# Output and FFN weights cast once to bf16 copies in DRAM, and loaded from there by another queue

### Which function is being tuned?

```python
for layer in range(2):
    hn = rmsnorm(h, norm_mix_g[layer])
    proj = hn @ in_w                                  # layer 0: S5 and SSD; layer 1: retention and GLA
    mix = jnp.concatenate([mixer_a(proj), mixer_b(proj)], axis=-1) @ out_w
    h = h + mix
    hn = rmsnorm(h, norm_ffn_g[layer])
    h = h + (jax.nn.silu(hn @ w_gate) * (hn @ w_up)) @ w_down
return rmsnorm(h, final_norm_g)
# D_MODEL 1024, FFN_HIDDEN 2816, out_w 1536x1024 in layer 0 and 2048x1024 in layer 1
```

### What was edited?

Four DRAM tensors in bf16 are added. In `project_xbc`, the last projection of layer 0, GpSimd's queue is given 19 casting copies from DRAM to DRAM, for layer 0, behind the loads of that projection's own weights. Layer 1's 19 copies are given to the same queue in layer 0's woven stage, one in every eight units. `f_stream` loads its tiles from the copies, without a cast, on the SP queue, which also carries the mixer's loads; SP waits for the layer's copies ahead of the first tile.

```diff
+def weight_copies(C, layer):
+
+    I, out = C.I, []
+    for src, dst in ((I[f"p_out{layer}"], C.bf[f"p_out{layer}"]), (I["p_gu"][layer], C.bf["p_gu"][layer]),
+                     (I["p_dn"][layer], C.bf["p_dn"][layer])):
+        n = src.shape[0] // 4
+        for i in range(n):
+            out.append((dst[4 * i:4 * i + 4].rearrange("u p f -> (u p) f"), src[4 * i:4 * i + 4].rearrange("u p f -> (u p) f")))
+    return out
@@
+    C.bf = {n: C.dram("b" + n[1:], SPEC[n], BF16) for n in ("p_out0", "p_out1", "p_gu", "p_dn")}
+    C.copied = [C.event(f"weights_copied{i}", dma=True, sw=True) for i in range(2)]
@@ project_xbc, pool()
+        for dst, src in weight_copies(C, 0):
+            nc.gpsimd.dma_start(out=dst, in_=src).then_inc(*C.copied[0].inc())
@@ f_stream
-    w_in = C.slots("f_w_in", R, sw=True)
+    w_in = C.slots("f_w_in", R)
...
-    Wo, Wg, Wd = I[p_out], I["p_gu"][layer], I["p_dn"][layer]
+    Wo, Wg, Wd = C.bf[p_out], C.bf["p_gu"][layer], C.bf["p_dn"][layer]
+    copies = weight_copies(C, 1) if layer == 0 else []
@@ load(n)
         if n >= R:
-            g.wait_ge(*f_mm.at(n - R))
-        g.dma_start(out=ring[n % R][:, 0:k, :].rearrange("p k f -> p (k f)"), in_=src).then_inc(*w_in[n % R].inc())
+            nc.sync.wait_ge(*f_mm.at(n - R))
+        nc.sync.dma_start(out=ring[n % R][:, 0:k, :].rearrange("p k f -> p (k f)"), in_=src).then_inc(*w_in[n % R].inc())
@@ pool()
-        for n in range(R - 1):
-            load(n)
+        n = 0
...
-                n = b * UNITS + u + R - 1
-                if n < total:
-                    load(n)
+                if u % 8 == 4 and n < len(copies):
+                    g.dma_start(out=copies[n][0], in_=copies[n][1]).then_inc(*C.copied[1].inc())
+                    n += 1
                 yield
@@ sp()
+        nc.sync.wait_ge(*C.copied[layer].now())
+        for n in range(R - 1):
+            load(n)
...
                 mix_load(b, u)
+                n = b * UNITS + u + R - 1
+                if n < total:
+                    load(n)
                 yield
```

### What does the profiler show before the change?

The page is one execution under the profiler, slowest core; times in us unless marked ns, Lnnn a source line. Parts: engine busy times, 40 slices in busy tenths (PEclk is TensorE's granted clock), DMA queues, the critical chain, the costliest instruction groups (busy, mean ns, idle before and its releaser), DMA issues.

```text
span 3192.3 us, 36684 instructions; the slowest of 8 cores (3157.9 to 3192.3 us)
## 1 busy us (share of the span) xinstructions
PE 2213.4 (69%) x11750; PEld 1051.2 (33%) x11940; DVE 1341.2 (42%) x1956; ACT 836.5 (26%) x1212; POOL 818.6 (26%) x1005
## 2 busy tenths in 40 slices
PE   4565660343489898989526667697748989889873
PEld 3231220332134343434212222243323544444332
DVE  4113556686755454521443333211154434253224
ACT  3132431011234352411210034212233323132112
POOL 0000004130545343422012420002234435343210
PEclk7787775566589999999768887798858999999985
DMA  3213101001289887879201231343338989889852
GB/s 107 43 52 44 41 24 38 2 15 29 60 132 156 134 148 133 135 122 153 49 13 30 48 59 45 85 116 81 95 103 145 179 153 178 141 154 149 126 95 106
DMA packets 258856, 296.77 MB, mean 93 GB/s; under 512 B 112704, under 2 KB 169536, under 8 KB 258416
## 3 DMA queue, kind: packets, MB, share of 16 engines
q0 software_dynamic: 120080, 187.28, 37.9%
q1 hardware_dynamic: 138592, 107.15, 11.3%
HBM read 429.55 MB, written 52.04 MB: 151 GB/s over the span
## 4 chain that ended last, share of the span: by engine, by line
PE 28%; DVE 8%; DMA 5%; ACT 3%; POOL 3%; issue 3%; SPq 1%; DVEq 0%; ACTq 0%; POOLq 0%; PEldq 0%
PE f_ps L1303 9%; PE pv L2256 7%; PE f_ps L1316 4%; PE f_ps L1290 3%; DMA a_V<-d_V 2%; POOL r L1959 1%; DMA wn<-od_in_w 1%; DMA wv<-od_in_w 1%; SPq L2354 1%; PE pn L1988 1%; PE pl L2117 1%; PE ftp L355 1%; DVE r L2011 1%; DVE fyn L368 1%; DVE bc L2180 1%
## 5 line engine op out<-in xcount | busy, mean ns | idle before, releaser
L1303 PE MATMUL f_ps<-f_hn,f_w 128*128 128x512 bf16 x2746 | 637.7, 386 | 68.4 <-DVE f_hn L1386 63.9
L1303 PEld LDWEIGHTS f_ps<-f_hn,f_w 128*128 128x128 bf16 x2816 | 274.6, 99 | 390.0 <-issue 89.9
L1316 PE MATMUL f_ps<-f_aT,f_w 128*128 128x512 bf16 x1376 | 310.3, 381 | 2.6 <-DMA f_w<-p_dn 0.8
L1245 POOL DMA_DIRECT2D f_w<-p_gu x352 | 189.9, 540 | 451.9 <-PE f_ps L1303 376.7
L1370 DVE TENSOR_TENSOR f_aT<-f_sg,f_ps 128x512 bf16<-128x512 f32 x176 | 121.1, 688 | 374.9 <-PE f_ps L1303 339.0
L2256 PE MATMUL pv<-wv,hnT 128*128 128x512 bf16 x1003 | 229.9, 390 | 44.8 <-DMA wv<-od_in_w 43.5
L1346 ACT ACTIVATE f_sg<-f_ps 128x512 f32<-128x512 f32 x176 | 105.1, 597 | 329.6 <-PE f_ps L1303 329.1
L1316 PEld LDWEIGHTS f_ps<-f_aT,f_w 128*128 128x128 bf16 x1408 | 136.9, 98 | 163.0 <-issue 5.7
L1988 PE MATMUL pn<-hnT,wn 128*128 128x512 bf16 x249 | 72.8, 439 | 135.0 <-POOL wsw L1968 134.3
L2256 PEld LDWEIGHTS pv<-wv,hnT 128*128 128x128 bf16 x1024 | 102.1, 100 | 172.2 <-issue 57.9
L641 PE MATMUL px<-hnT,wx 128*128 128x512 bf16 x373 | 125.0, 491 | 42.4 <-ACT xr L664 22.4
(11 more groups left out here) (358 smaller groups left out, 3629.7 us busy)
## 6 DMA issues: line engine op xcount, KB each, us to landing
f_w<-p_gu POOLq DMA_DIRECT2D x352, 256.0 KB, 5.8
f_w<-p_dn POOLq DMA_DIRECT2D x128, 352.0 KB, 10.4
f_w<-p_out POOLq DMA_DIRECT2D x64, 256.0 KB, 6.2
f_w<-p_out POOLq DMA_DIRECT2D x64, 192.0 KB, 4.6
xt<-x SPq DMA_DIRECT2D x16, 512.0 KB, 4.8
wv<-od_in_w POOLq DMA_DIRECT2D x8, 1024.0 KB, 10.5
d_V<-vs SPq DMA_DIRECT2D x64, 128.0 KB, 1.7
d_G<-vs SPq DMA_DIRECT2D x64, 128.0 KB, 1.7
```

What stands on the lines that cost most here:

```text
L1245: g.dma_start(out=ring[n % R][:, 0:k, :].rearrange("p k f -> p (k f)"), in_=src).then_inc(*w_in[n % R].inc())
L1303: ins = t_.matmul(ps[m % 3][:], w[:, k, :], hn[:, k, :], start=(k == 0), stop=(k == KT - 1))
L1316: ins = t_.matmul(ps[(dt_ + 2) % 3][:], w[:, k, :], aT[:, f, :], start=(f == 0), stop=(f == FT - 1))
```

### How long did it take before?

| | |
|---|---|
| time, median of 3 | 3217.59 us (3194.24 to 3330.91) |
| span of the profiled execution, slowest core | 3192.3 us |
| TensorE busy | 2213.4 us (69%) |
| VectorE busy | 1341.2 us (42%) |
| ScalarE busy | 836.5 us (26%) |
| GpSimd busy | 818.6 us (26%) |
| weight tiles loaded (`f_w`) | 352 of 256 KB (gate, up), 128 of 352 KB (down), 64 of 256 KB and 64 of 192 KB (output) |
| issue to landing, median | 5.8 us, 10.4 us, 6.2 us and 4.6 us |
| HBM read, written | 429.55 MB, 52.04 MB |

### What was expected?

The prediction took TensorE to set the pace in the woven stretches, where the change acts most. Its terms summed as 3217 - 15 + 5, about 3207 us, with a range of 3150 to 3265 us.

### Faster or slower?

Run time went up by 6.2%.

| | before | after |
|---|---|---|
| time, median | 3215.8 us | 3405.8 us (3401.33 to 3407.26) |
| ratio to before, 95% interval | | 1.0621 (1.0573 to 1.0669) |
| span of the profiled execution | 3192.3 us | 3399.3 us |
| HBM read, written | 429.55 MB, 52.04 MB | 345.67 MB, 93.98 MB |
| GpSimd busy | 818.6 us | 500.7 us |

The kernel is slower by 190 us. These are medians of the eight cores, in us, for the stages that moved and for the second woven stage; the others agree within about 2 us.

What follows compares the result with a forecast made beforehand.

Steps and rivals of the forecast that it cites:

- no real change: Whole kernel: a time within 2% of before, given 0.81; faster by over 2% 0.10, slower by over 2% 0.09.
- The projection's stores there get slower, 0 to 15 us: Layer 0's last projection: the first 19 copies slow its stores by 0 to 15 us.
- 132 us of engines that were 0.22 busy: From 235 us on: the first 19 copies, 20.4 MB, hold the DMA engines, 0.22 busy before, for about 132 us.
- the casting loads' average rate: Casting queue before: 187.28 MB in 37.9% of the span, about 155 GB/s.
- The rival: Projection: first copies hold GpSimd or queue beyond it, half of 132 us on the path, about 3285 us; no separate chance.
- The other 19 copies were said to find room: First woven stretch: its plain loads leave room for the other 19 copies; no loss counted.
- TensorE was not waiting for the tile loads: Woven stretches: TensorE sets the pace, waiting 0.8 us for a weight tile between 2400 and 3090 us.
- The SP queue's order: SP waits for a ring slot ahead of mixer loads, but these are asked for early, so nothing is counted.
- some 360 forecast: GpSimd: 672 loads of about 540 ns removed, some 360 us of an engine that is not the bound.
- The 5 to 20 us: GpSimd's mixer work no longer queues behind weight loads: 5 to 20 us gained from TensorE's small waits.
- not by 250: Whole kernel: DMA work falls by 1083 - 565 - 270, about 250 us, nearly all off the path.

### Why was the prediction wrong?

The forecast was no real change, 3207 us with a range of 3150 to 3265; measured were 3405.8 us, 1.0621 of before.

**The main cause.** The 19 casting copies issued in the convolution's projection, in packets of up to 32 KB, held up the packets of every other transfer on the same DMA engines: an engine gives the two queues one packet each in turn. The bias of the convolution, 1536 packets of 4 bytes and the last of five such loads, landed 203.1 us after its issue and not 14.9, and the core computed nothing until then. The stage took 451.2 us and not 265.5, 186 of some 219 us that the stages lost. Cutting the same copies into 2 KB packets brought it to 307.7 us, 8 KB packets to 419.6 us; issuing them as 2 KB packets once the convolution's weights had landed brought it to 269.5 us, and the whole kernel to 1.0058 of before.

**The step that failed.** "The projection's stores there get slower, 0 to 15 us" was the term for these 19 copies; 186 us was measured. It counted bytes against idle capacity, 132 us of engines that were 0.22 busy, and looked only at the stores. The capacity was there: with the copies issued later and in small packets the engines were full for some 200 us and the stage lost 4 us. What counted was the number of packets that the other transfers have, and the time of one copy packet. About 137 packets of 4 bytes an engine were left when the projection's own weights were in, against 46 copy packets of up to 4.8 us: the numbers had to sit out all the copies. The stores would have stalled as well. With the copies in large packets issued after the bias, they held ScalarE 104 us. The copies themselves ran at some 108 GB/s written and took about 190 us, not 132: the casting loads' average rate was taken for them.

**The rival.** The account named as most strongly against the forecast was that the first copies hold GpSimd or its queue beyond the projection, with half of 132 us on the path, about 3285 us. It named the right place, but another mechanism. In the changed kernel GpSimd's hold, until 447.5 us, ended before the stage did, and the loss of 186 us was nearly three times those 66.

**The second miss.** The other 19 copies were said to find room in the first woven stage. It took 785.6 us and not 753.4. TensorE waited there some 31 us for weight tiles, and packets of 2, 8 or 32 KB made no difference (788.0, 787.0, 785.6 us). With these copies taken out of the stage it was back at 752.9 us. With one copy issued in 15 units, 15 of the 19 cost next to nothing, and four that left within 3 us cost 20 us. In the stretch with copies the DMA engines were 0.80 busy on average (1200 to 1400 us), so there was room on average; but 16 of the 19 copies left in pairs, where before the change a wait for TensorE had stood ahead of each of GpSimd's tile loads. That the pairs and bursts are the cause fits these runs, but no run changed them alone.

**What was right.** On most cores TensorE was not waiting for the tile loads, so lighter loads brought nothing: the second woven stage, with the new loads and no copies, went from 766.1 to 767.7 us in the median core, though a median tile of gate and up landed in 2.8 us and not 5.8. The SP queue's order cost nothing either: with no copies in the first woven stage it took 752.9 us, and 753.4 before.

**What was partly right.** GpSimd's busy time fell by 318 us, of some 360 forecast. The 360 came from 672 removed loads; there were 608 (352, 128, 64 and 64). The 5 to 20 us that this was to free on TensorE's path, by GpSimd's mixer work, did not come: with no copies in it the first woven stage was 0.5 us shorter. A gain of that size came by a path that the prediction had left out: on the slowest core of before TensorE waited 15.0 us for one load of the mixer in the second woven stage, with the DMA engines 1.03 busy around it, and that stage took 786.5 us there and at most 767.6 us on any core after. It goes with the slowest core losing 190 us where the stages of the median cores lost 219. DMA work fell by 160 us and not by 250.

The Trainium skill, "DMA: Bandwidth & Descriptors", section "Rules for kernel authors", advises to coalesce many small transfers into one large transfer. No run here tests that, as every kernel with copies issued the same 38 transfers of 0.8 to 1.4 MB and changed only their packets; it was the packets of up to 32 KB that cost what shared the engines 186 us.

### What carries over to other kernels?

Before a bulk transfer is put where "the DMA engines are idle", count the packets, not the bytes, of everything else that is in flight there: each waits for one packet of the bulk transfer, so a load of single numbers, or a store that others wait for, is stretched by its packets per engine times that packet's time. Cut the bulk into packets about as long as its neighbours', and issue it behind the loads that start the stage. Look, too, at what paces an engine's issues: here copies planned one in eight units left in pairs, and copies planned one in fifteen once left four at a time, on an engine that no longer waited for TensorE, and the four cost 20 us. And compare the slowest core with the median one, as a wait that only one core has can be the whole difference in the metric.

### What did the runs show of the hardware that was not expected?

- Two queues share a DMA engine packet by packet, to the packet: 507 against 507 in 100 us, with packets of 4 bytes on one side and up to 32 KB on the other. An engine came to a 4-byte number every 3.2 us on average; one behind a 32 KB packet waited 4.76 us.
- A contiguous cast from DRAM to DRAM went out in packets of up to 32 KB written, 4.8 us each at 32 KB, at some 108 GB/s a core with all eight copying.
- Engines that are full need not slow a stage down: at a DMA share of 1.04 for 140 us, with 2 KB packets, TensorE kept the pace it had without copies (busy 60% of the time and 61%, the stage 4.0 us longer).
- GpSimd's `drain` waited for its casting transfers to land, not for their issue: 19 copies issued by 575 us held a stage's end until 762 us, and the stage took 251.7 us and not 109.9. Seven such drains, in six kernels, each ended 1.2 to 1.4 us after the last copy packet.
